# Order of the token spans in the products that read pieces as they are made

### What is the reference?

```python
D_MODEL = 1024; SEQ = 512; CTX_LEN = 256; DEPTH = 2; D_FF = 4 * D_MODEL

def token_mixer(h, hc, p, rope_hd, rope_mla, with_ctx_out):
    za, zb, zr, zd = jnp.split(h @ p['w_in'], IN_CUTS, axis=-1)
    zac, zbc, zrc, zdc = jnp.split(hc @ p['w_in'], IN_CUTS, axis=-1)
    ...
    y = merge_groups(outs) @ p['w_out']

def sq_relu_mlp(h, w1, w2):
    return jnp.square(jax.nn.relu(h @ w1)) @ w2
```

### Which lines change?

In products with `ready`, the loop over slabs k was outside and the two spans inside: six matmuls for each slab, after its wait. Now the spans are outside: all eight slabs for the 512 latent tokens, with the waits, and then all eight for the 256 context tokens. Products without `ready` had this order and keep it. The matmuls are the same ones.

```diff
--- before.py
+++ after.py
@@ -1470,25 +1470,15 @@
 
 
                 pe.wait_ge(s_used[q], fill + 2)
-                spans = ((0, LAT), (LAT, TOK)) if t == TOK else ((0, LAT),)
-
-                def part(k, a, b):
-
+                for a, b in ((0, LAT), (LAT, TOK)) if t == TOK else ((0, LAT),):
                     out = ps[:, o + a:o + b]
-                    w1, w2 = (w[q % 2][:, k * P:(k + 1) * P] for w in (whi, wlo))
-                    mm(out, w1, hi[:, k, a:b], k == 0, False)
-                    mm(out, w1, lo[:, k, a:b], False, False)
-                    return mm(out, w2, hi[:, k, a:b], False, k == KT - 1)
-
-                if ready is None:
-                    for a, b in spans:
-                        for k in range(KT):
-                            ins = part(k, a, b)
-                else:
                     for k in range(KT):
-                        pe.wait_ge(ready[0], ready[1] + k)
-                        for a, b in spans:
-                            ins = part(k, a, b)
+                        if ready is not None and a == 0:
+                            pe.wait_ge(ready[0], ready[1] + k)
+                        w1, w2 = (w[q % 2][:, k * P:(k + 1) * P] for w in (whi, wlo))
+                        mm(out, w1, hi[:, k, a:b], k == 0, False)
+                        mm(out, w1, lo[:, k, a:b], False, False)
+                        ins = mm(out, w2, hi[:, k, a:b], False, k == KT - 1)
                 return ins
 
             def tile_sums(l, which, first, last):
```

### What did one profiled run look like?

How to read it: one execution, slowest core, us unless ns; L and a number is a source line. 1 busy time by engine, 2 the same in 40 slices (tenths; PEclk the granted TensorE clock), 3 DMA queues, 4 the chain that set the end, 5 groups by cost and what they waited for, 6 DMA issues and landing times.

```text
span 2398.9 us, 45856 instructions
## 1 busy us (share of the span) xinstructions
PE 2212.7 (92%) x19352; PEld 1788.6 (75%) x19352; DVE 996.9 (42%) x1512; ACT 676.0 (28%) x1184; POOL 772.8 (32%) x546
## 2 busy tenths in 40 slices
PE   5999988879989899999999899988889988999997
PEld 3888566559966788888888578756559965888886
DVE  3003365475653732414142510345565655442443
ACT  3110455642222211112121220146642223221221
POOL 2432342013132223232333243236104133444443
PEclk9999999988999999999999899999978999999998
DMA  6211100120021211121113231110020023232321
GB/s 259 99 54 48 71 1 0 58 71 3 4 78 64 88 62 61 63 68 61 61 61 131 97 112 53 41 65 0 27 101 3 4 80 118 93 98 95 96 96 61
DMA packets 45412, 162.55 MB, mean 68 GB/s; under 512 B 5504, under 2 KB 5504, under 8 KB 45024
## 3 DMA queue, kind: packets, MB, share of 16 engines
q1 hardware_dynamic: 44480, 157.89, 19.4%
q0 software_dynamic: 800, 2.69, 0.3%
HBM read 158.46 MB, written 2.10 MB: 67 GB/s over the span
## 4 chain that ended last, share of the span: by engine, by line
PE 79%; DVE 12%; ACT 4%; issue 3%; POOL 1%; DMA 0%; SPq 0%; POOLq 0%; ACTq 0%; DVEq 0%
PE ps L1460 76%; DVE small L1160 2%; PE ps L1785 2%; DVE part_h L1058 1%; DVE hT L1051 1%; ACT flat L774 1%; DVE xT L1076 1%; ACT flat L792 1%; DVE ps L1157 1%; DVE flat L1074 1%; POOL flat L544 1%; DVE part_h L1329 1%; PE ps L2046 0%; DVE flat L1444 0%; DMA xT<-xT_dram 0%
## 5 line engine op out<-in xcount | busy, mean ns | idle before, releaser
L1460 PE MATMUL ps<-part_hi,wparts 128*128 128x512 f32 (+1 forms) x3072 | 822.7, 354 | 21.4 <-DVE part_h L1058 7.9
L1460 PEld LDWEIGHTS ps<-part_hi,wparts 128*128 128x128 f32 x3072 | 546.9, 191 | 112.6 <-DVE part_h L1058 12.0
L525 POOL TENSOR_TENSOR wparts<-flat,wparts 128x1024 fp32r<-128x1024 f32 x184 | 446.4, 2426 | 525.8 <-ACT wparts L974 520.0
L1460 PE MATMUL ps<-flat 64*64 64x32 f32 (+8 forms) x8812 | 493.6, 264 | 55.3 <-ACT flat L792 28.6
L1460 PE MATMUL ps<-part_h,wparts 128*128 128x512 f32 (+1 forms) x1536 | 543.8, 354 | 0.0
L1460 PEld LDWEIGHTS ps<-flat 64*64 64x64 f32 (+4 forms) x8812 | 381.8, 147 | 156.1 <-issue 76.5
L1460 PE MATMUL ps<-part_mlp,wparts 128*128 128x512 f32 (+1 forms) x1536 | 415.5, 357 | 13.6 <-DVE part_h L1058 8.9
L1460 PEld LDWEIGHTS ps<-part_h,wparts 128*128 128x128 f32 x1536 | 294.6, 192 | 39.6 <-issue 1.4
L1460 PEld LDWEIGHTS ps<-part_mlp,wparts 128*128 128x128 f32 x1536 | 275.4, 191 | 57.7 <-POOL wparts L525 8.9
L974 ACT ACTIVATE wparts<-flat 128x1024 fp32r<-128x1024 f32 x112 | 118.8, 1061 | 694.9 <-PE ps L1460 694.9
L1460 PE MATMUL ps<-part_lo,wparts 128*128 128x512 f32 (+1 forms) x768 | 272.2, 354 | 0.0
(11 more groups left out here) (202 smaller groups left out, 1935.3 us busy)
## 6 DMA issues: line engine op xcount, KB each, us to landing
flat<-w_dram SPq DMA_DIRECT2D x128, 512.0 KB, 3.4
flat<-wmod_dram SPq DMA_DIRECT2D x88, 512.0 KB, 5.7
flat<-win_dram SPq DMA_DIRECT2D x40, 512.0 KB, 3.5
flat<-wout_dram SPq DMA_DIRECT2D x16, 512.0 KB, 3.5
hT<-wmod_dram SPq DMA_DIRECT2D x8, 512.0 KB, 7.7
xT<-xT_dram SPq DMA_DIRECT2D x8, 384.0 KB, 6.4
flat<-rope_dram SPq DMA_DIRECT2D x2, 1024.0 KB, 6.2
out_dram<-xT SPq DMA_DIRECT2D x8, 256.0 KB, 2.0
```

The lines of the kernel that those rows point to most:

```text
L525: pool.tensor_tensor(wlo[q % 2], src, whi[q % 2], ALU.subtract).then_inc(s_used[q], 1)
L1460: return pe.matmul(out, lhsT, rhs, start=start, stop=stop)
```

### What were the times without the change?

| | |
|---|---|
| median of 3 executions | 2402.36 us (2400.68 to 2406.78) |
| profiled execution, its own time | 2400.68 us |
| its span | 2398.9 us |
| PE busy | 2212.7 us (92%) |
| PE weight loads | 1788.6 us (75%) |
| VectorE, ScalarE, GpSimd | 42%, 28%, 32% |
| chain that ended last | PE 79%, DVE 12%, ACT 4%, issue 3% |
| granted TensorE clock, mean | 0.961 |
| PE busy between 803 and 870 us (MLP, layer 0) | 66.97 of 67.00 us |

### What did the forecast say?

TensorE was taken to set the pace around all six products. The terms summed as 2402.4 + 5.0 + 4.5 + 2 = 2413.9 us; the prediction was 2413.5 us, range 2408 to 2420.

### Did it help?

Change in run time: +0.70%.

The changed kernel took 2419.12 us (median of 4, 2417.46 to 2426.33) beside 2404.57 us for the kernel before (median of 4: the three executions above and one of 2407.24 us). Three more executions of the changed kernel took 2419.24, 2421.26 and 2426.30 us. The ratio is 1.0070, with a 95% interval of 1.0050 to 1.0092: 16.8 us slower (12 to 22). In a second comparison, the last of the experiments, the ratio was 1.0053 (1.0033 to 1.0072), 12.8 us. The profiled span grew by 17.0 us, from 2398.9 to 2415.9 us, at a mean granted clock of 0.955 in place of 0.961.

The account below looks back on a forecast made before the run.

Parts of the forecast that it names:

- The tail of the norm-fed products: Layer 0, first products of input projection and w1: 256-wide matmuls kept for the end, 2.5 us more each, +5.0 us.
- The clock: Same two norm-fed products: clock may fall or stay low longer, 0 to 3 us each, estimated 2 us together.
- The w2 wait: First w2 product of each turn, layer 0: TensorE stands 1.1 us for h1's last piece, four times, +4.5 us.
- Absorbed waits: Following products: if weight parts ended their waits, a late TensorE would catch up; time stays at 2402 us, same 0.13.
- The count of products: Layer 0: the change acts on six products, first of input projection, first of w1, four of w2.
- The starting point: Whole kernel before the change: 2402.4 us, to which the forecast added its terms.

### Why was the prediction right in its mechanism and wrong in size?

The forecast was a slowdown of 11 us, from 2402.4 to 2413.5 us, range 2408 to 2420; its terms were 5.0 us for work left behind the last slab of two products, 4.5 us for a wait in w2 and 2 us for the clock. The measured ratio of 1.0070, on 2404.57 us, gives 2421.4 us, 16.8 us slower: the direction was right, and this lies above the range. The interval (12 to 22 us) reaches back into it, and the changed kernel's own median of 2419.1 us lies just inside. Two steps failed: the wait in w2 was put too low, 4.5 us where 5.9 us were measured, and the scatter between executions of one kernel, 10.0 us between two traces, had no term.

**Main cause.** Taking all latent slabs before all context slabs takes away work that TensorE had while the next or the last slab was still being made, and puts it behind the last one. Two products are fed by an RMS norm (the first of the input projection and the first of w1), one slab every 2.1 us; there it cost 6.4 to 8.0 us in the traces, since the context matmuls came late and partly at half clock. In the MLP's four turns the first w2 product reads h1, the squared ReLU of the w1 products; there it cost 6 us, since TensorE now stood idle for h1's last slab. With the new order in w2 alone the kernel was 7.7 us slower (4.6 to 11.1), and with it in the norm-fed products alone 5.1 us slower (1.7 to 8.2). Both together gave 16.8 us (12 to 22) in the first comparison and 12.8 us (7.9 to 17.3) in a second.

**The tail of the norm-fed products: right.** The prediction said that 21 more matmuls of 256 columns would stand behind the last slab, 2.5 us for each of two products. With the clock held at full the tail took 3.72 us; it was 1.2 us before: 2.5 us.

**The clock: right as a size, and shown.** The prediction put 2 us on both products together, from TensorE's lower load between slabs. In the four traces with the new order in the norm-fed products (two of the changed kernel, one with that order in these products alone, one with it there and w2's last slab held back), the two tails took together 10.4, 10.1, 9.6 and 8.8 us in place of 7.4 at full clock, so 1.4 to 3.0 us, mean 2.3. When matmuls that are thrown away gave TensorE its old load between the slabs, both tails ran at full clock (1.00, beside 0.74 and 0.62 in the changed kernel's first trace). The Trainium skill, in "TensorE: Matmul & The Clock Gate", section "Part 1: The HAM clock gate", says that the lower clock is the default and that activity releases it; that experiment agrees. Its section "Terms" puts the penalty at the time below full clock times one minus the ratio: for the MLP's tail, of which 4.2 us (to 811.3) were at half clock, that estimate is 4.2 us x 0.5 = 2.1 us, and the trace has 5.6 - 3.7 = 1.9 us.

**The w2 wait: mis-sized.** The prediction had TensorE standing 1.1 us for h1's last slab in each of four turns, 4.5 us; the traces have 1.46 us, 5.85 us. It took a matmul at 864.08 us for the product's first, but that was the second: the high-by-high matmul had started 0.23 us earlier, in the trace of the kernel before:

```profile
...
863.85 0.40 PE L1460 MATMUL ps<-part_hi,wparts 128*128 128x512 f32 x1
```

In the changed kernel's trace the seven slabs are issued in 7 x 0.68 = 4.78 us, and the last part of h1 is written 6.19 us after the product's start (871.00 to 877.19), so 1.41 us are missing, and the restart adds 0.05. In the trace's idle time one reads only 1.29 us, since a matmul's recorded end lies behind the next one's start. With slabs 0 to 6 taken for both spans and slab 7 put last for both, 7.3 us of matmuls stood ahead of it, the wait was gone and the four turns were 0.4 us shorter than in the kernel before. That shows that the wait, and not the order itself, costs.

**Absorbed waits: did not happen.** The prediction's way to an unchanged time was that later products, waiting for weight parts, would absorb the late TensorE. In the changed kernel's first trace VectorE's work was 8.6 us behind the kernel before in the MLP's second turn, then 10.05 and 11.5, and 13.0 us behind at the MLP's end: each turn added its 1.46 us and none gave any back.

**The count of products: incomplete.** The prediction spoke of six products. Ten change their order; in the other four (one in the input loop's second turn and three w1 products) all slabs are there. With the new order in w1 and not in w2, a turn of the MLP took 133.50 us beside 133.56 us before, so they cost nothing.

**The starting point: no term for it.** The sum of the three terms as measured is 5.0 + 2.3 + 5.9 = 13.2 us, against 11.5 us in the prediction's sum (2413.9 us, of which it then made 2413.5). That agrees with the 12.8 us of the second comparison. The first comparison's 16.8 us is 5.3 us above the prediction's sum; the mis-sized wait accounts for 1.4 us of this and the clock for 0.3. In its pair of traces 3.3 us arose in code that the change does not touch, where the clock was at half for 12.7 us longer; a second trace of the kernel before, with the same code, was 10.0 us longer than its first (2408.9 beside 2398.9 us), with clocks of 0.957 and 0.961, and its median was 2409.9 us over 28 executions and 2408.2 over 17 in the later comparisons. The changed kernel shows no such shift: 2419.1 us in the first comparison and 2418.1 us in the second. So the 2402.4 us on which the prediction stood were most likely a low sample, though those executions ran on another chip. The prediction put nothing on how far executions of one kernel lie apart, and its range of 12 us left too little for it.

**What stays open.** With the new order in the norm-fed products alone, these cost 7.2 us in the trace and the kernel 5.1 us in the times. With w2's wait taken away and the norm-fed products in the new order, the time was 0.7 us over the kernel before (2.2 under to 3.6 over), where the trace has 6.4 us at those products. The clocks say where to look. Both traces have 17 us more at half clock around the two products than the kernel before, which by itself would lower the mean clock by 17 x 0.5 / 2412 = 0.0035 (an estimate). The mean over 28 executions of the kernel before was 0.9568, and over 12 each of these two kernels 0.9542 and 0.9558, so 0.0026 and 0.0010 lower: in the second of them the clock was at half for some 12 us less elsewhere, by the same estimate. Why, and whether it is more than scatter (single executions lie between 0.951 and 0.961), the runs do not settle. So that the norm-fed products lengthen the whole kernel by the full 6.4 to 8.0 us is not shown by the times. Nor was it found why TensorE stood some 1.8 us in each of three MLP turns of the kernel with the matmuls that are thrown away, where the profile names no releaser.

### What carries over to other kernels?

When operands arrive one by one, give the consumer everything that an arrival allows before it waits for the next: count the work ahead of the last arrival against the time at which it comes, and the work left behind it. If a different order is wanted for the pieces that are there anyway, hold back only the last piece; here that removed the wait in w2 altogether. Before a small change is forecast from one trace, ask how far two traces of the same kernel lie apart: here 10.0 us, nearly the size of the change.

### What did the runs show of the hardware?

Less work in the same waiting time also kept the clock low for longer. With three 512-wide matmuls per 2.11 us, around the MLP's first product the clock was at half (1.2 GHz) for 20.5 us in each of four traces, part of it behind the last slab; with 1.05 us of work per slab it was at half for 10.2 us in each of four, and full (2.4 GHz) behind the last slab. In the input projection's first product it was at half for 3.4 to 6.8 us in the first four and never in the others. And the same program differs between executions by as much as this change costs: 28 executions of the kernel before on one chip took 2403.4 us (mean granted clock 0.961) to 2418.4 us (0.951).
